# A bias row made in the first stage of a decoder kernel, its inputs loaded through ScalarE's queue

## Chip, cores and metric

The kernel runs on all 8 cores of one Trainium2 chip. The metric is the device time of one execution, in microseconds, of the slowest core. Before the change the median of three runs is 311.81 us (311.5 to 312.95).

## What is computed

A decoder trunk of two layers over 512 tokens and 1024 features, in float32. Layer 0 is attention in which an indexer selects the keys, layer 1 a causal convolution; each is followed by a squared-ReLU MLP. The change concerns the attention of layer 0, and in it the relative bias on the logits. The reference, cut to that:

```python
proj = h @ w_in
c_q, c_kv, k_idx, w_idx = jnp.split(proj, [D_CQ, D_CQ + D_CKV, D_CQ + D_CKV + IDX_DIM], axis=-1)
...
score = jnp.einsum('bqh,bqhs->bqs', wi, jax.nn.relu(jnp.einsum('bqhd,bsd->bqhs', qi, k_idx)))
_, idx = lax.top_k(score, k_sel)                      # 128 keys for each query
logits = jnp.einsum('bqhc,bqkc->bqhk', ql, kv).astype(jnp.float32)
bias = rel_bias[t5_bucket(t[None, :, None] - idx)]    # by the distance of query and key alone
logits = logits + jnp.moveaxis(bias, -1, 2).astype(jnp.float32)
p = jax.nn.softmax(logits, axis=-1)
```

## The kernel before

Each core owns 64 rows and computes 32 more as a halo, 96 in all, against all 512 keys. There is no traffic between the cores. The order on each engine is written out by hand: `program` has one block for each engine (`sp`, `pool`, `act`, `dve`, `pe`), each runs its instructions in order, and semaphores join them.

The bias depends only on the distance of query and key, so the kernel makes one short row of it for each head: `relb` (32 buckets x 16 heads) times `onehot` (32 x 319, 1 where a distance falls into a bucket) gives 16 x 319 values in PSUM. The reader finds the steps of this row as follows.

- SP loads, in this order: eight feature tiles of the first inputs (L260, one DMA each, with the token features and the rows of `w_in` for 128 features), `wqidx`, `caus`, `relb` (L264), `onehot` (L265), `own_x`, `wuq`, `vec`, `wuk`, `wuv`, then the weight chunks 0, 1 and 2 by `load` (L274).
- PE multiplies `relb` and `onehot` at L941 into bank 0, once the heads before have been read from that bank (`sc_relu` 7). This stands behind the index scores and the transposes of `factors` (L937) and ahead of the sums of L945 and L947.
- ScalarE copies the row to `revs` (L387) and writes it to DRAM as `rev_dram` (L389).
- SP waits for that write (`rev_out`, L279) and then loads the skewed bands (L281): 96 rows x 16 heads x 224 values, each row of the band one value further along the row in DRAM. Behind it come the weight chunks from 3 on. Chunks from 10 on wait for places in the ring of 18 that the attention still uses (`slot_free`, L239).
- POOL subtracts the bands from the logits, head by head (L335), VectorE adds the selection's mask and takes the maximum (L656), ScalarE takes the exponentials (L428).

The first stage works feature tile by feature tile. For tile k, VectorE scales the weights by the gains (L597), ScalarE squares the features (L359), and VectorE adds up these squares (L603); VectorE takes up the weights of tile k before the squares of tile k - 1, and ScalarE's square k from 2 on waits for sums of VectorE. PE multiplies: two products for the latent queries (L876), two for the index keys (L881), and for the first three tiles at once the four products of the latent keys (`latent_keys`, L870), into banks 4 to 7. The latent keys of the other tiles come later, among the index scores and after them. The scores go to VectorE, which selects the 128 highest in 16 rounds (L644, L646). Meanwhile PE makes the query features (L894), the latent queries (L965) and the logits (L989).

The lines on PE around the bias row's matmul:

```python
            last.then_inc(scale_mm, 1)
            pe.wait_ge(rel_in, 32)
            pe.wait_ge(sc_relu, 7)
            pe.matmul(ps[0:HEADS, 0, 0:REV], relb, onehot, start=True, stop=True).then_inc(rev_mm, 1)

            pe.wait_ge(ksum_rdy, 1)
```

Of the kernel before, what the change touches and what calls it, by code (L numbers as in the profile page):

```python
# [7 lines left out]
ACT = mybir.ActivationFunctionType  # L8
# [6 lines left out]
HEADS, D_HEAD = 16, 64  # L15
# [18 lines left out]
KB = SEQ // P  # L34
# [3 lines left out]
REV = ROWS - 1 + BAND  # L38
# [15 lines left out]
CHUNKS = C_MLP1 + 8 * GROUPS  # L54
# [41 lines left out]
def program(nc, first_in, own_x, causal, vectors, rel_bias, buckets, w_qidx, w_uq, w_uk, w_uv,  # L96
            b_pw2, norm_final, weights, out):
    rev_dram = nc.dram_tensor("reversed_bias", (HEADS, REV), F32, kind="Internal")
    ctx = ExitStack()
    with ctx:  # L100
# [16 lines left out]
        ps = ctx.enter_context(nc.psum_tensor("ps", [P, 8, 512], F32))  # L117
# [34 lines left out]
        relb, onehot, revs = sc[0:NB, 3328:3344], sc[0:NB, 3344:3344 + REV], sc[0:HEADS, 3840:3840 + REV]  # L152
# [64 lines left out]
        def at(c):  # L217
            return ring[:, c % RING, :]
# [20 lines left out]
        def slot_free(sp, c):  # L239
            if c >= RING:  # L240
                sp.wait_ge(used, c - RING + 1)
            elif c >= EARLY + 6:

                sp.wait_ge(pv_mm, HEADS // 2)
            elif c >= EARLY + 2:

                sp.wait_ge(pt_mm, 4 * (c - EARLY - 1))
            elif c >= EARLY:

                sp.wait_ge(kT_mm, 1)  # L250
                sp.wait_ge(bias_added, HEADS)
# [3 lines left out]
        @block.sync  # L255
        def _(sp):
            for i, (first, end) in enumerate(X_PARTS):

                places = slice(G_PLACES + (SEQ + W_IN) * first if first else 0, G_PLACES + (SEQ + W_IN) * end)
                sp.dma_start(attn_a[:, 4096 - G_PLACES + places.start:4096 - G_PLACES + places.stop],  # L260
                             first_in[:, places]).then_inc(x_in[i], 16)
            sp.dma_start(wqidx[:, :, :], w_qidx).then_inc(wq_in, 16)
            sp.dma_start(caus, causal).then_inc(caus_in, 16)
            sp.dma_start(relb, rel_bias).then_inc(rel_in, 16)  # L264
            sp.dma_start(onehot, buckets).then_inc(rel_in, 16)  # L265
            sp.dma_start(x[:, :], own_x).then_inc(xo_in, 16)
            sp.dma_start(wuq[:, :, :], w_uq).then_inc(wuq_in, 16)
            sp.dma_start(vec[:, :], vectors).then_inc(vec_in, 16)
            sp.dma_start(wuk[:, :, :], w_uk).then_inc(wu_in, 16)
            sp.dma_start(wuv, w_uv).then_inc(wu_in, 16)  # L270

            def load(c):
                slot_free(sp, c)
                sp.dma_start(at(c), weights[c]).then_inc(ring_in[c % RING], 16)  # L274

            load(0)
            load(1)
            load(2)
            sp.wait_ge(rev_out, 16)  # L279
            skewed = bass.AP(tensor=rev_dram, offset=0, ap=[[1, ROWS], [REV, HEADS], [1, BAND]])  # L280
            sp.dma_start(band[:, :, :], skewed).then_inc(band_in, 16)  # L281
            for c in range(3, CHUNKS):
                load(c)
                if c == C_MLP0 + 12:

                    sp.wait_ge(x_rdy, len(PIECES))
                    sp.dma_start(bp2, b_pw2).then_inc(bias_in, 16)
                    sp.dma_start(nfin, norm_final.to_broadcast([OWN, D])).then_inc(nfin_in, 16)

            sp.wait_ge(y_rdy, 2)  # L290
            sp.dma_start(out, y).then_inc(out_done, 16)
            sp.wait_ge(out_done, 16)
# [45 lines left out]
        def _(act):  # L338
# [7 lines left out]
            def load_table(function):  # L346
# [2 lines left out]
                act.activation(small[:, 231:232], ones[:, 0:1], function).then_inc(table_rdy, 1)  # L349
                act.wait_ge(table_rdy, tables[0])  # L350

            tables = [0]
            act.wait_ge(const_rdy, 2)
            load_table(ACT.Exp)
            for k in range(KT):
                act.wait_ge(x_in[X_PART[k]], 16)
                if k >= 2:
                    act.wait_ge(ssum_add, max(k - 2, 1))
                act.activation(sqk[:, k % 2, :], xkT[:, k, :], ACT.Square, scale=(EPS / D) ** 0.5).then_inc(sqk_rdy, 1)  # L359
            act.wait_ge(cq_mm, 1)  # L360
            for n in range(2):
                act.activation(cqT[:, n, :], newest_first(ps[:, 2 + n, 0:ROWS]), ACT.Copy,
# [15 lines left out]
            for h in range(IDX_HEADS):  # L378
# [4 lines left out]
                if h == 3:  # L383
                    act.wait_ge(ksum_mm, 1)
                    act.activation(v4, ps[:, 3, 408:412], ACT.Copy).then_inc(ksum_rdy, 1)
            act.wait_ge(rev_mm, 1)
            act.activation(revs, ps[0:HEADS, 0, 0:REV], ACT.Copy).then_inc(rev_rdy, 1)  # L387
            act.wait_ge(rev_rdy, 1)
            act.dma_start(rev_dram.ap(), revs).then_inc(rev_out, 16)  # L389
            act.wait_ge(cqsum_mm, 1)  # L390
            act.wait_ge(ones_rdy, 2)
            act.activation(ss5[:, 0:4], ps[:, 3, 412:416], ACT.Copy).then_inc(stat_rdy, 1)
# [467 lines left out]
        def _(pe):  # L860
# [8 lines left out]
            def latent_keys(b, k):  # L869
                return pe.matmul(ps[:, 4 + b, 0:P], xkT[:, k, P * b:P * b + P], win[:, k, Q_COLS:W_IN], start=k == 0,  # L870
                                 stop=k == KT - 1)

            for k in range(KT):
                pe.wait_ge(win_rdy, k + 1)
                for n in range(2):
                    last = pe.matmul(ps[:, 2 + n, 0:ROWS], win[:, k, KW_COLS + P * n:KW_COLS + P * n + P],  # L876
                                     xkT[:, k, SEQ - ROWS:SEQ], start=k == 0, stop=k == KT - 1)
                if k == KT - 1:
                    last.then_inc(cq_mm, 1)
                for half in range(2):  # L880
                    last = pe.matmul(ps[0:KW_COLS, half, 0:256], win[:, k, 0:KW_COLS], xkT[:, k, 256 * half:256 * half + 256],  # L881
                                     start=k == 0, stop=k == KT - 1)
                    if k == KT - 1:
                        last.then_inc(kid_mm, 1)
                if k < EARLY_KEYS:
                    pe.wait_ge(ckvw_rdy, k + 1)
                    for b in range(KB):
                        latent_keys(b, k)

            def feature_tiles(bank, w, first, n, place=0):  # L890
# [45 lines left out]
            for b in range(KB):  # L936
                last = pe.transpose(ps[0:ROWS, 2, P * b:P * b + P], factors[:, b, :], ident[:, :])  # L937
            last.then_inc(scale_mm, 1)
            pe.wait_ge(rel_in, 32)
            pe.wait_ge(sc_relu, 7)  # L940
            pe.matmul(ps[0:HEADS, 0, 0:REV], relb, onehot, start=True, stop=True).then_inc(rev_mm, 1)  # L941

            pe.wait_ge(ksum_rdy, 1)
            for b in range(KB):
# [10 lines left out]
            feature_tiles(3, wuq, 4, 4).then_inc(qh_mm, 1)  # L955
            pe.wait_ge(wu_in, 32)
            pe.wait_ge(qh_rdy, 2)
            pe.wait_ge(rev_rdy, 1)
            pe.wait_ge(scaled, 1)
            for n in range(2):  # L960

# [302 lines left out]
            for half in range(2):  # L1264
                pe.wait_ge(dsq_rdy, half + 1)
                last = pe.matmul(ps[:, 5, 0:HALF * OWN], ones[:, :], dsq[:, HALF * OWN * half:HALF * OWN * (half + 1)],
                                 start=half == 0, stop=half == 1)
# [4 lines left out]
            for part in range(4):  # L1272
                pe.wait_ge(silu_rdy, 2 * part + 2)
                chunk_wait(pe, C_PW2 + part)
                for i in range(2):
                    k = 2 * part + i
# [90 lines left out]
```

## Time and profile before

| | us |
|---|---|
| median of 3 runs | 311.81 |
| lowest and highest run | 311.5, 312.95 |
| the profiled execution | 311.76 |
| its span, slowest core (0) | 310.0 |
| spans of all cores | 307.3 to 310.0 |
| PE busy, of the span | 293.9 (95%) |
| VectorE busy | 111.8 (36%) |
| ScalarE busy | 108.9 (35%) |
| POOL busy | 17.0 (5%) |
| DMA, mean rate | 302 GB/s |

Times in the views are microseconds from the start of the core's span. PE is TensorE, DVE VectorE, ACT ScalarE; SPq and ACTq are the queues on which SP and ScalarE issue DMAs. A line of a timeline has the start, the duration, engine, line, operation, what is written and read, how often, and in brackets how long the engine stood idle before it and what ended that. Matmuls overlap in the pipeline, so a group's duration can reach into the next.

### The profile page before, as it was taken

Reading aid. Unit: us, or ns where it says so; the run is one execution under the profiler, and the core shown is the slowest. Engines: PE = TensorE matmul, PEld = TensorE weight load, DVE = VectorE, ACT = ScalarE, POOL = GpSimd, SP = SyncE. Lnnn points to the kernel's source line nnn. Section 1 sums busy time; section 2 is a strip of 40 time slices with the busy share of each in tenths; the row PEclk is TensorE's granted clock in tenths of the full one; section 3 lists DMA queues with packets and bytes.
Section 4 is the critical chain, followed back from the end, with each engine's and each line's share of the span. In section 5 each row is a group of like instructions: output and inputs, shape, how many; then the busy total and the mean of one; then the engine's idle time right before and its main releaser. Section 6 shows DMA issues by size and latency. Waiting matters only on the chain.

```text
span 310.0 us, 5384 instructions; the slowest of 8 cores (307.3 to 310.0 us)
## 1 busy us (share of the span) xinstructions
PE 293.9 (95%) x2241; PEld 144.7 (47%) x2241; DVE 111.8 (36%) x277; ACT 108.9 (35%) x286; POOL 17.0 (5%) x36
## 2 busy tenths in 40 slices
PE   6989989999999999999999999999989999999990
PEld 5864952356643533534434436636474333333320
DVE  1667899868424000000000233878952300000004
ACT  2346367796701101200211013888835101101203
POOL 1004216320000000000000000000000000000000
PEclk9999999999999999999999999999999999999996
DMA  7999769999955999999999999999999999999901
GB/s 173 305 277 361 253 152 283 325 377 309 361 170 153 327 334 349 344 344 344 332 336 349 346 331 333 336 341 331 356 350 320 334 336 355 343 346 340 353 32 35
DMA packets 15483, 93.56 MB, mean 302 GB/s; under 512 B 1649, under 2 KB 3361, under 8 KB 5090
## 3 DMA queue, kind: packets, MB, share of 16 engines
q1 hardware_dynamic: 15426, 93.19, 89.9%
q8 instruction: 18, 0.29, 0.5%
q14 instruction: 7, 0.06, 0.1%
q10 hardware_dynamic: 32, 0.02, 0.0%
HBM read 92.92 MB, written 0.28 MB: 301 GB/s over the span
## 4 chain that ended last, share of the span: by engine, by line
PE 81%; ACT 8%; DMA 5%; DVE 3%; SPq 1%; issue 1%; DVEq 0%; ACTq 0%
PE ps L1015 44%; PE ps L1023 12%; ACT attn_b L517 5%; DMA ring<-w_qidx 5%; PE ps L989 4%; PE ps L979 2%; PE ps L1057 2%; PE ps L999 2%; PE ps L1239 2%; PE ps L894 2%; PE ps L917 2%; PE ps L870 2%; PE ps L1146 2%; PE ps L864 1%; SPq L260 1%
## 5 line engine op out<-in xcount | busy, mean ns | idle before, releaser
L1015 PE MATMUL ps<-ring,sc 128*64 128x512 f32 (+1 forms) x448 | 88.2, 536 | 1.0 <-issue 0.6
L1015 PE MATMUL ps<-ring,attn_b 128*64 128x512 f32 x256 | 56.5, 595 | 0.0
L1015 PEld LDWEIGHTS ps<-ring,sc 128*64 128x64 f32 x448 | 30.1, 136 | 47.4 <-issue 41.3
L1015 PEld LDWEIGHTS ps<-ring,attn_b 128*64 128x64 f32 x256 | 17.8, 137 | 34.7 <-issue 34.7
L464 ACT ACTIVATE attn_b<-ps 128x512 f32<-128x512 f32 x8 | 4.8, 597 | 80.2 <-PE ps L1015 61.8
L720 DVE SCALAR_TENSOR_TENSOR x<-ps,small,x 32x256 f32<-32x256 f32 x4 | 1.9, 481 | 78.6 <-PE ps L1023 78.5
L1023 PE MATMUL ps<-ring,sc 128*32 128x256 f32 (+1 forms) x576 | 26.8, 334 | 0.0
L517 ACT ACTIVATE attn_b<-sc,vec 128x64 f32<-128x64 f32 x96 | 24.4, 343 | 3.6 <-DVE sc L760 3.6
L1023 PEld LDWEIGHTS ps<-ring,sc 128*32 128x32 f32 x576 | 16.4, 110 | 13.1 <-issue 7.4
L845 DVE SCALAR_TENSOR_TENSOR x<-ps,small,x 64x512 f32<-64x512 f32 x2 | 1.5, 748 | 55.8 <-PE ps L1015 55.7
L455 ACT ACTIVATE sc<-x 96x1024 f32<-96x1024 f32 (+1 forms) x3 | 3.2, 1058 | 38.3 <-DVE x L726 21.1
L989 PE MATMUL ps<-attn_b 128*96 128x512 f32 x32 | 15.1, 610 | 0.9 <-ACT attn_b L419 0.9
L1239 PE MATMUL ps<-attn_b,ident 128*128 128x512 f32 x32 | 14.9, 604 | 0.6 <-ACT attn_b L517 0.6
L1023 PE MATMUL ps<-ring,attn_b 128*32 128x256 f32 x256 | 14.6, 380 | 0.0
L424 ACT ACTIVATE ring<-ps,small 96x512 f32<-96x512 f32 x16 | 10.9, 681 | 4.3 <-PE ps L989 4.3
L864 PE MATMUL ps<-ones 128*128 128x128 f32 x68 | 10.7, 313 | 1.7 <-POOL ident L299 1.7
L864 PEld LDWEIGHTS ps<-ones 128*128 128x128 f32 x68 | 9.8, 223 | 4.6 <-issue 2.9
L428 ACT ACTIVATE ring<-ring,small 96x512 f32<-96x512 f32 x16 | 11.4, 715 | 1.3 <-DVE small L656 1.3
L335 POOL TENSOR_TENSOR ring<-ring 96x224 f32<-96x224 f32 x16 | 10.5, 672 | 14.9 <-DMA ring<-reversed_bias 8.6
L644 DVE MAX8 small<-sc 96x8 f32<-96x512 f32 x16 | 11.1, 691 | 0.6
L474 ACT ACTIVATE attn_b<-ps 128x512 f32<-128x512 f32 x8 | 4.8, 597 | 17.5 <-PE ps L1149 10.5
L1023 PEld LDWEIGHTS ps<-ring,attn_b 128*32 128x32 f32 x256 | 7.9, 110 | 6.1 <-issue 1.3
(169 smaller groups left out, 314.4 us busy)
## 6 DMA issues: line engine op xcount, KB each, us to landing
ring<-weights SPq DMA_DIRECT2D x80, 1024.0 KB, 23.9
ring<-first_in SPq DMA_DIRECT2D x7, 484.0 KB, 10.2
ring<-reversed_bias SPq DMA_DIRECT2D x1, 1344.0 KB, 9.5
ring<-w_uq SPq DMA_DIRECT2D x1, 1024.0 KB, 18.4
ring<-w_qidx SPq DMA_DIRECT2D x1, 512.0 KB, 15.6
attn_b<-w_uk SPq DMA_DIRECT2D x1, 512.0 KB, 17.7
attn_b<-w_uv SPq DMA_DIRECT2D x1, 512.0 KB, 19.6
ring<-first_in SPq DMA_DIRECT2D x1, 492.0 KB, 5.4
```

The source lines that it names most:

```text
L335: pool.tensor_tensor(lg[:, h, NEAR:SEQ], lg[:, h, NEAR:SEQ], band[:, h, :], ALU.subtract).then_inc(bias_added, 1)
L424: act.activation(lg[:, h, :], ps[0:ROWS, 6 + h % 2, :], ACT.Copy, scale=r5[0:ROWS, 4:5]).then_inc(lg_rdy, 1)
L428: act.activation(lg[:, t, :], lg[:, t, :], ACT.Exp, scale=-1.0, bias=nmax[:, t:t + 1], accum_out=sums[:, t:t + 1]).then_inc(ex_rdy, 1)
L517: last = act.activation(act_taps[batch % ACT_PLACES][:, m, j, :], uT[:, 2 * g + m, i:i + OWN], ACT.Identity, scale=col(V_DW, TAPS * (2 * g ...
L644: dve.max(m8, score).then_inc(taken, 1)
L864: pe.matmul(ps[:, bank, 0:P], ones[:, :], ones[:, :], start=True, stop=True)
L870: return pe.matmul(ps[:, 4 + b, 0:P], xkT[:, k, P * b:P * b + P], win[:, k, Q_COLS:W_IN], start=k == 0, stop=k == KT - 1)
L894: last = pe.matmul(ps[:, bank, place + ROWS * t:place + ROWS * t + ROWS], w[:, k, f], cqT[:, k, :], start=k == 0, stop=k == 1)
L989: pe.matmul(ps[0:ROWS, 6 + h % 2, :], qlT[:, h, :], ckvT, start=True, stop=True).then_inc(lg_mm, 1)
L1015: mm = pe.matmul(ps[OWN * half:OWN * half + OWN, bank, 0:n], side, w[:, n * half:n * half + n], start=first, stop=last)
L1023: mm = pe.matmul(ps[HALO * q:HALO * q + HALO, bank, 0:n], side, w[:, n * q:n * q + n], start=first, stop=last)
L1239: pe.matmul(unit_sums(g), ident[:, :], batch, start=number == 0, stop=number == ACT_BATCHES).then_inc(batch_summed, 1)
```

## The change

- `relb` and `onehot` are loaded by ScalarE's queue, as its first two instructions, no longer by SP.
- PE multiplies them behind the index-key products of feature tile 0, into bank 7, after a wait for both transfers. The fourth latent key product of tile 0, which writes to bank 7 too, waits until the row has been copied.
- ScalarE copies the row and writes it to DRAM behind the square of tile 0.
- SP issues no weight chunk ahead of the bands: it waits for the row in DRAM right after `wuv`, loads the bands, and then all chunks in order.
- PE's wait for the copy ahead of the latent queries is dropped.

```diff
@@ sync
             sp.dma_start(caus, causal).then_inc(caus_in, 16)
-            sp.dma_start(relb, rel_bias).then_inc(rel_in, 16)
-            sp.dma_start(onehot, buckets).then_inc(rel_in, 16)
             sp.dma_start(x[:, :], own_x).then_inc(xo_in, 16)
...
-            load(0)
-            load(1)
-            load(2)
             sp.wait_ge(rev_out, 16)
             skewed = bass.AP(tensor=rev_dram, offset=0, ap=[[1, ROWS], [REV, HEADS], [1, BAND]])
             sp.dma_start(band[:, :, :], skewed).then_inc(band_in, 16)
-            for c in range(3, CHUNKS):
+            for c in range(CHUNKS):
                 load(c)
@@ scalar
+            act.dma_start(relb, rel_bias).then_inc(rel_in, 16)
+            act.dma_start(onehot, buckets).then_inc(rel_in, 16)
             tables = [0]
...
                 act.activation(sqk[:, k % 2, :], xkT[:, k, :], ACT.Square, scale=(EPS / D) ** 0.5).then_inc(sqk_rdy, 1)
+                if k == 0:
+                    act.wait_ge(rev_mm, 1)
+                    act.activation(revs, ps[0:HEADS, 7, 0:REV], ACT.Copy).then_inc(rev_rdy, 1)
+                    act.wait_ge(rev_rdy, 1)
+                    act.dma_start(rev_dram.ap(), revs).then_inc(rev_out, 16)
...
-            act.wait_ge(rev_mm, 1)
-            act.activation(revs, ps[0:HEADS, 0, 0:REV], ACT.Copy).then_inc(rev_rdy, 1)
-            act.wait_ge(rev_rdy, 1)
-            act.dma_start(rev_dram.ap(), revs).then_inc(rev_out, 16)
@@ tensor
                     if k == KT - 1:
                         last.then_inc(kid_mm, 1)
+                if k == 0:
+                    pe.wait_ge(rel_in, 32)
+                    pe.matmul(ps[0:HEADS, 7, 0:REV], relb, onehot, start=True, stop=True).then_inc(rev_mm, 1)
                 if k < EARLY_KEYS:
                     pe.wait_ge(ckvw_rdy, k + 1)
                     for b in range(KB):
+                        if k == 0 and b == KB - 1:
+
+                            pe.wait_ge(rev_rdy, 1)
                         latent_keys(b, k)
...
-            pe.wait_ge(rel_in, 32)
-            pe.wait_ge(sc_relu, 7)
-            pe.matmul(ps[0:HEADS, 0, 0:REV], relb, onehot, start=True, stop=True).then_inc(rev_mm, 1)
...
             pe.wait_ge(qh_rdy, 2)
-            pe.wait_ge(rev_rdy, 1)
             pe.wait_ge(scaled, 1)
```

## Rows read from the trace of the kernel before

**Rows 1.** Spans of the cores and their mean granted TensorE clock.

```profile
core 0: 310.0 us, clock 0.992
...
core 5: 309.8 us, clock 0.991
```

**Rows 2.** The page, part 4: shares of the chain that ended last, by engine.

```profile
PE 81%; ACT 8%; DMA 5%; DVE 3%; SPq 1%; issue 1%; DVEq 0%; ACTq 0%
```

**Rows 3.** Waits of PE, core 0, whole span: total us, times, longest us.

```profile
PE ps L894 <- DMA ring<-w_qidx: 0.3, 1, 0.3
```

**Rows 4.** Chain that ended last in order of time, core 0: start, us, what.

```profile
31.43 0.64 PE ps L941 x2
...
73.44 1.73 PE ps L1015 x8
```

**Rows 5.** Timeline of PE, core 0, first stage.

```profile
6.56 0.69 PE L876 MATMUL ps<-ring 128*128 128x96 f32 x4 [1.32 <-DVE ring L597]
...
7.95 1.05 PE L870 MATMUL ps<-ring 128*128 128x128 f32 x8
8.84 0.58 PE L876 MATMUL ps<-ring 128*128 128x96 f32 x4
...
19.06 0.69 PE L876 MATMUL ps<-ring 128*128 128x96 f32 x4 [0.58 <-DVE ring L597]
...
20.93 2.02 PE L894 MATMUL ps<-sa,ring 128*128 128x96 f32 x16 [0.32 <-DMA ring<-w_qidx]
```

**Rows 6.** Timeline of PE, core 5, first stage.

```profile
6.90 1.17 PE L876 MATMUL ps<-ring 128*128 128x96 f32 x4 [1.47 <-DVE ring L597]
...
10.89 0.58 PE L876 MATMUL ps<-ring 128*128 128x96 f32 x4
...
21.70 2.00 PE L894 MATMUL ps<-sa,ring 128*128 128x96 f32 x16
```

**Rows 7.** Timeline of ScalarE and its DMA queue, core 0.

```profile
0.72 1.28 ACT L349 ACT_TABLE_LOAD   x1 [0.72 <-PEq L1359]
...
7.61 0.63 ACT L359 ACTIVATE sc<-ring 128x512 f32<-128x512 f32 x1 [0.80 <-DMA ring<-first_in]
...
32.11 0.43 ACT L387 ACTIVATE sc<-ps 16x319 f32<-16x319 f32 x1 [1.37 <-PE ps L941]
32.56 0.35 ACTq L389 DMA_DIRECT2D reversed_bias<-sc  x1
...
61.74 0.71 ACT L428 ACTIVATE ring<-ring,small 96x512 f32<-96x512 f32 x1
```

**Rows 8.** Timeline of VectorE, core 0.

```profile
9.51 0.58 DVE L597 TENSOR_SCALAR ring<-ring 128x328 f32<-128x328 f32 x2 [1.31 <-DMA ring<-first_in]
10.01 0.68 DVE L603 TENSOR_TENSOR sc<-sc 128x512 f32<-128x512 f32 x1
11.54 0.59 DVE L597 TENSOR_SCALAR ring<-ring 128x328 f32<-128x328 f32 x2 [0.84 <-DMA ring<-first_in]
...
58.69 0.69 DVE L656 CUSTOM_DVE_ANT_0 ring<-ring,sc 96x512 f32<-96x512 f32 x1
```

**Rows 9.** DMA issues, core 0: number, size, median us from issue to landing.

```profile
ring<-reversed_bias SPq DMA_DIRECT2D x1, 1344.0 KB, 9.5
...
ring<-first_in SPq DMA_DIRECT2D x1, 492.0 KB, 5.4
...
sc<-buckets SPq DMA_DIRECT2D x1, 39.9 KB, 15.2
reversed_bias<-sc ACTq DMA_DIRECT2D x1, 19.9 KB, 6.3
```

**Rows 10.** Busy by stretch, core 0: engines (instructions), granted clock, DMA share, GB/s.

```profile
15.00:20.00 5.00, 4.42 (x27) 3.20 (x26) 3.36 (x9) 1.81 (x4) 0.00 (x0) 1.00 0.92 283
```

**Rows 11.** Timeline of SP's DMA issues, core 0.

```profile
10.90 5.17 SPq L274 DMA_DIRECT2D ring<-weights  x3
```

**Rows 12.** Timeline of POOL, core 0.

```profile
61.06 0.68 POOL L335 TENSOR_TENSOR ring<-ring 96x224 f32<-96x224 f32 x1 [3.73 <-ACT ring L424]
```

## The prediction

> **What bounds the kernel now.** I began with the cores: core 0 sets the time and core 5 is 0.2 us behind it, so a gain on core 0 alone is worth 0.2 us [rows 1]. The profiled execution took 311.76 us around a span of 310.0, so 1.76 us lie outside the span; it stands 0.05 us below the median of the three runs (311.81), and I sum against 311.76. The shares of the chain that ended last give PE 81% and DMA 5% [rows 2], and in the list of what PE waited for only one releaser of eleven is a DMA, w_qidx with 0.3 us [rows 3]. No row there is a weight chunk. Transfers of weights that start earlier or later are therefore not the question; the question is what PE's own order of instructions looks like up to the logits. The chain in order of time has the old bias row's matmul (L941) on it with 0.64 us [rows 4].
>
> Then PE's timeline of the first stage on core 0 [rows 5]. PE starts feature tile 0 at 6.56, its early latent keys at 7.95, tile 1 at 8.84, and from then on finds work until the last tile: it stands idle 0.58 us before that one, and 0.32 us more before L894, for w_qidx. So 0.90 us are free on core 0 ahead of 20.93. On core 5 there is none: its first tile ran from 6.90 to 10.89, 3.99 us against 2.28 on core 0, with matmuls of the same form at 1.17 instead of 0.69 us, and L894 follows at 21.70 with no idle time noted [rows 6].
>
> **The change part by part.** *The matmul of L941 leaves its place.* Behind it stand, in order, the sums of L945 and L947, the rest of the latent keys, the query features and the latent products, all on PE's chain, so its 0.64 us come off everything up to the logits [rows 4]. Is something else then last? The exponentials start at 61.74 on ScalarE behind a logits copy that PE releases [rows 7], while VectorE's first masked row starts at 58.69 and lasts 0.69 [rows 8]: 2.36 us of slack, 1.7 afterwards. The chain of top-k rounds does not become the bound. Term: -0.64.
>
> *ScalarE's copy and DMA issue leave theirs* (0.43 and 0.35 us, [rows 7]). ScalarE waited before and after them for PE, so this is in the first term already. Cost or gain of its own: 0; the cover is PE's stream, and without it 0.78 us would count.
>
> *The matmul goes behind the first feature tile.* Two instructions, 0.64 us at the price of L941. On core 0 PE comes to the last tile 0.64 - 0.58 = 0.06 us late, and that vanishes in the 0.32 us for w_qidx. Term on core 0: 0. On core 5 nothing absorbs it: +0.64, and at the pace that its first tile had (1.17 / 0.69 = 1.7 times) +1.09.
>
> *PE waits there for the inputs* (32 on rel_in). Behind that wait stand the whole of the first stage's matmuls. PE gets there at 7.95 on core 0 [rows 5]. ScalarE's first instruction starts at 0.72, and at 0.35 us an issue both transfers are out by 1.42 [rows 7]. How long the second takes is not shown. Lower bound: what the very first transfer takes, 5.4 us, so 6.8. The only transfer that ScalarE's queue carried took 6.3 us [rows 9], beside a busy queue of SP's: 7.7. Upper bound: what onehot took at its old place, 15.2 us, all of it behind SP's earlier transfers: 16.6, a stall of 8.7 us. I take 6.3, the row of the same queue and of about the same size (19.9 against 39.9 KB): no stall, with 0.2 us to spare. This is the narrowest step of the prediction.
>
> The Trainium skill ("DMA: Bandwidth & Descriptors", section "Issuing engines are not separate DMA queues") says that transfers of several issuing engines run on the same 16 DMA engines and interleave, and that a second issuer saves only issue time. By that the inputs would share the engines with tiles 0 and 1 and not overtake them. No run here shows the two queues together at the start; the sum by the row is no stall, by the rule a landing anywhere up to that of tile 1 or 2, which is the rival below.
>
> *42 KB move ahead of the first inputs* (onehot's 39.9 and relb's 32x16 floats). At the 283 GB/s of the stretch 15 to 20 us [rows 10] that is 0.15 us later for the last tile and for w_qidx. Bounds: 0, if they fit between other packets, and 0.70, if SP's first transfer stands behind both issues. Core 0's L894 starts when w_qidx lands: +0.15.
>
> *PE waits for the copy before the fourth latent key of tile 0.* The copy takes 0.43 us, the three keys before it about 0.67 (three quarters of the 0.89 from 7.95 to 8.84): hidden. ScalarE's second square moves: matmul to 8.65, copy to 9.08, issue to 9.46, so it starts near 9.5 instead of 7.61 and ends at 10.1. VectorE adds it then, near 10.2 instead of 10.01, is done by 10.9 at 0.68, and that is before it takes up tile 3 at 11.54 [rows 7, 8]: 0. If the inputs were later by more than the 0.6 us left there, VectorE would scale tile 3 late, too, but PE, late by the same, has it in time.
>
> *SP issues two transfers fewer, then waits for the row before any weights.* Queued behind the wait are the bands and all chunks. The row leaves ScalarE at 9.5 and lands near 15.8 at 6.3 us; the bands need 9.5 more [rows 9] once the queue is free. The three chunks that SP had issued from 10.90 on [rows 11] come behind them. PE first uses a chunk at 73.44 [rows 4], over 40 us later than all that: 0 from this, and as little from earlier bands, since POOL's additions were released by logits copies, not by the bands, when the exponentials began [rows 12].
>
> Sum on core 0: -0.64 + 0 + 0.15 = -0.49, a span of 309.5. On core 5: -0.64 + 0.64 (to 1.09) = 0 to +0.45, 309.8 to 310.25. The slowest core stays near 309.8: **311.5 us** with the 1.76 around it. That is 0.1% below before, and about 0.5%, 1.56 us, is what a measurement of this kernel can tell from no change.
>
> **The rivals.** *The inputs come late and PE stalls in tile 0; slower.* The place is the wait on rel_in; from a landing at 7.95 on PE stands still on core 0, and from 8.85 on (0.90 of slack used, 0.64 paid and 0.64 gained) the kernel is slower. If onehot lands with tile 2, which VectorE took up at 9.51 [rows 8], the stall is 1.56 us. PE would then have stood still about as long as core 5 did before its first matmul (1.47), after which tile 0 cost that core 3.99 - 2.28 = 1.71 us more [rows 5, 6]; core 0 stood still 1.32 us without that loss, so it is a risk, not a rule. 1.56 + 0.64 + 1.71 - 0.90 - 0.64 = +2.4: **314.1 us**. For it: onehot took 15.2 us before. Against: there it was issued behind nine large transfers, here with the first. The Trainium skill's rule of interleaving, cited above, speaks for a part of this. A landing as at the old place would give 8.7 + 0.64 - 0.90 - 0.64 = +7.8, 319.6. Chance 0.14 together.
>
> *The wait on the bands was worth more than the chain tells; faster.* Every core gains the 0.64, and the ordering behind it, 7 chunks that came after the bands, pulls PE's later stages forward. For it: SP issued nothing from 16.07 (10.90 + 5.17, [rows 11]) until the row had landed at 38.9 (32.56 + 6.3, [rows 7, 9]). Against: none of PE's waits is for a chunk [rows 3]. Without a further 0.9 us from there the time is 311.76 - 0.64 = **311.1**, which is still no change; beyond 0.5% 0.05.
>
> *The change only trades places.* Core 5's account holds for whichever core sets the time: the matmul is paid in the first stage and saved later, and the first transfers start up to 0.70 us late: 310.25 + 0.70 + 1.76 = **312.7**. For it: core 5 has no idle time. Against: most of core 0's first stage has. Chance 0.25.
>
> **How the numbers follow.** Forecast 0.56, trade 0.25, late inputs 0.14, more gain 0.05. Within 0.5% are the first two and no others, 0.81; faster has 0.05 and slower 0.14. The range goes from 311.1 less the 0.3 by which the lowest run lies under the median, 310.8, to the trade's 312.7 and the same 0.3, **310.8 to 313.0**; it leaves out the late inputs and the larger gain.
>
> **What would show it.** Right: on ScalarE two issues near 0.7; rel_in landed before PE's early keys, with no idle time on PE ahead of the early keys of tile 0; L945's sums and everything to the logits about 0.5 us earlier on core 0; w_qidx landing 0.1 to 0.2 us later; bands landed before 40 us and no PE wait on a chunk. Wrong: idle time on PE in tile 0 that ends with a DMA of onehot, slow matmuls after it, an idle time before the last tile that is gone; or, the other way, stages behind 75 us that get shorter.

## The result, and the profile after

The kernel became slower: a median of 314.86 us against 312.84 us for the kernel before in the same set of runs. The ratio is 1.0061 with a 95% interval of 1.004 to 1.0082; from the 311.81 us shown at the top this makes some 313.7. The forecast of 311.5 us within 310.8 to 313.0 was wrong, and so was "within 0.5%", though for that the interval reaches down to 0.4%. The comparisons, and the counts of cores below, leave out every execution that is over 1.5% above the fastest of its kernel or has one die behind the other at a lower clock, and the three profiled executions with twelve warm-up products are among these.

The profiled execution took 314.86 us. First the cores of the kernel after (span, mean granted clock), against [rows 1]:

```profile
core 0: 307.7 us, clock 0.992
core 1: 312.2 us, clock 0.991
core 2: 307.8 us, clock 0.996
core 3: 313.1 us, clock 0.992
core 4: 307.4 us, clock 0.992
core 5: 311.6 us, clock 0.992
core 6: 311.8 us, clock 0.994
core 7: 307.5 us, clock 0.995
```

The cores fall into two groups. Four end at 307.4 to 307.8 us, earlier than all but one core before (307.3 to 310.0); the other four end 1.6 to 3.1 us after the slowest core of before. No mean over the cores tells this, and the metric is the slowest. Next, PE's timeline on core 0, one of the quick ones, against [rows 5]:

```profile
5.23 0.82 PE L874 MATMUL ps<-ring 128*128 128x96 f32 x4
5.89 1.03 PE L879 MATMUL ps<-ring 128*72 128x256 f32 x4
6.85 0.71 PE L885 MATMUL ps<-sc 32*16 32x319 f32 x2
7.48 1.16 PE L868 MATMUL ps<-ring 128*128 128x128 f32 x8
8.48 0.58 PE L874 MATMUL ps<-ring 128*128 128x96 f32 x4
...
20.44 2.02 PE L898 MATMUL ps<-sa,ring 128*128 128x96 f32 x16 [0.53 <-DMA ring<-w_qidx]
```

L885 is the bias row's matmul at its new place. It takes 0.71 us, PE did not stand idle for its inputs, and PE still comes to the query features (L898) 0.53 us ahead of w_qidx. The same on core 3, the slowest, against [rows 6]:

```profile
6.14 1.17 PE L874 MATMUL ps<-ring 128*128 128x96 f32 x4 [0.70 <-DVE ring L595]
7.10 1.91 PE L879 MATMUL ps<-ring 128*72 128x256 f32 x4
8.94 1.24 PE L885 MATMUL ps<-sc 32*16 32x319 f32 x2
10.11 2.07 PE L868 MATMUL ps<-ring 128*128 128x128 f32 x8
11.98 1.01 PE L874 MATMUL ps<-ring 128*128 128x96 f32 x4
12.78 1.91 PE L879 MATMUL ps<-ring 128*72 128x256 f32 x4
14.48 1.11 PE L868 MATMUL ps<-ring 128*128 128x128 f32 x8
15.44 0.58 PE L874 MATMUL ps<-ring 128*128 128x96 f32 x4
...
24.07 2.00 PE L898 MATMUL ps<-sa,ring 128*128 128x96 f32 x16
```

Of core 5 before, [rows 6] leave these out:

```profile
7.86 1.91 PE L881 MATMUL ps<-ring 128*72 128x256 f32 x4
9.57 1.49 PE L870 MATMUL ps<-ring 128*128 128x128 f32 x8
...
13.07 0.58 PE L876 MATMUL ps<-ring 128*128 128x96 f32 x4
```

Compare the durations on core 3 with those on core 0 line by line: 1.91 for 1.03, 1.24 for 0.71, 2.07 for 1.16, 1.01 for 0.58. PE runs at about half pace from 6.14 until near 14.5 us, through tiles 0 and 1, and after 6.14 no idle time is noted. Cores 1 and 6 look the same. I read this pace as TensorE's lower level, 1.2 GHz, although the column of the granted clock says 1.00 there: a core's column shows 1.00 until its first record of the clock. Durations of equal forms have to be compared instead; in an execution below the column does show 0.50, with the same 2.08 and 1.01 us. The time of the first record, which in these traces is one at full clock, tells when the half pace ends: 14.60 us on core 3, 13.10 and 14.68 on cores 1 and 6, 4.9 to 7.3 on the other five; before, 10.46 on core 5 and 4.9 to 7.3 on the other seven.

From 6.14 to tile 2 core 3 needs 9.30 us. Before, core 0 needed 4.45 (6.56 to 11.01), and core 5, then the only core at half pace through its index keys, 6.17 (6.90 to 13.07). From tile 2 to the query features core 3 takes 8.63 us (15.44 to 24.07), and so did core 5 before (13.07 to 21.70): its loss lies ahead of tile 2. L898 starts at 24.07, 3.14 us later than L894 on core 0 before [rows 5].

ScalarE's queue and engine on core 3, against [rows 7]:

```profile
0.73 0.43 ACTq L347 DMA_DIRECT2D sc<-rel_bias  x1
1.18 0.44 ACTq L348 DMA_DIRECT2D sc<-buckets  x1
...
10.22 0.43 ACT L359 ACTIVATE sc<-ps 16x319 f32<-16x319 f32 x1 [3.83 <-PE ps L885]
10.68 0.32 ACTq L361 DMA_DIRECT2D reversed_bias<-sc  x1
```

Its DMA issues (number, KB, median us from issue to landing), against [rows 9]:

```profile
ring<-reversed_bias SPq DMA_DIRECT2D x1, 1344.0 KB, 22.3
...
sc<-buckets ACTq DMA_DIRECT2D x1, 39.9 KB, 6.8
reversed_bias<-sc ACTq DMA_DIRECT2D x1, 19.9 KB, 6.0
sc<-rel_bias ACTq DMA_DIRECT2D x1, 2.0 KB, 4.1
```

onehot landed 6.8 us after its issue at 1.18, at 7.98; PE wanted it at 8.94. On core 5 PE was there first and stood idle 0.58 us for it. It then stood idle 1.09 us for w_qidx, so without the first wait the second would have been longer: the 0.58 us cost nothing in the end. Core 5 ended at 311.6 at full pace from tile 1 on. Of its 3.9 us behind core 0, 2.36 are there at L898, where both waited for w_qidx (22.80 against 20.44); 1.5 more come with a wait of the kind shown below. The bands landed 22.3 us after an issue near 16.7 (10.68 + 6.0), at 39.0.

The longest wait of PE on core 3 behind its first products, whole span, against [rows 3]:

```profile
PE ps L1015 <- issue: 1.2, 1, 1.2
```

No wait is for a chunk. This one stands at 207 us and ends with nothing that the profile shows; core 0 had the like before, 0.56 us at 204.03. What it costs is seen from the query features to the end of the span. Before, this took 288.0 to 288.1 us on five cores and 288.25 on core 7, and 289.0 to 289.1 on cores 0 and 6, which have such a wait; after, it takes 287.2 us on five cores and 288.8 to 289.0 on cores 1, 3 and 5, which have one. So behind the first stage the change saves 0.84 us, and the wait costs 1.0 us before and 1.5 to 1.8 after. For core 3 against core 0 of before that makes 3.14 - 0.84 + 0.80 = 3.1 = 313.1 - 310.0. Without these waits the slowest core of before would be core 5 at 309.8 and of after core 6 at 311.8, 2.0 us apart.

### The profile page after: what moved, and what is told of

It reads as the page before. It is cut to its first block, busy times and chain, and to the rows that moved or that the text cites. A ratio compares the mean times of both kernels' runs of the same rounds, so it can differ in the third digit from the quotient of the medians.

```text
span 313.1 us, 5382 instructions; the slowest of 8 cores (307.4 to 313.1 us)
## 1 busy us (share of the span) xinstructions
PE 297.7 (95%) x2241; PEld 147.4 (47%) x2241; DVE 112.3 (36%) x277; ACT 108.8 (35%) x286; POOL 17.9 (6%) x36
## 4 chain that ended last, share of the span: by engine, by line
PE 85%; ACT 8%; DVE 3%; DMA 2%; issue 1%; DVEq 0%; ACTq 0%
PE ps L1015 44%; PE ps L1023 12%; ACT attn_b L515 5%; PE ps L989 4%; PE ps L879 3%; PE ps L868 3%; PE ps L979 2%; PE ps L1057 2%; PE ps L999 2%; PE ps L1239 2%; PE ps L921 2%; PE ps L898 2%; DMA ring<-first_in 2%; PE ps L1146 1%; PE ps L874 1%
## 5 line engine op out<-in xcount | busy, mean ns | idle before, releaser
L1015 PE MATMUL ps<-ring,sc 128*64 128x512 f32 (+1 forms) x448 | 88.4, 536 | 1.6 <-issue 1.2
L1015 PE MATMUL ps<-ring,attn_b 128*64 128x512 f32 x256 | 56.5, 595 | 0.0
L1015 PEld LDWEIGHTS ps<-ring,sc 128*64 128x64 f32 x448 | 30.2, 136 | 48.1 <-issue 41.9
L1015 PEld LDWEIGHTS ps<-ring,attn_b 128*64 128x64 f32 x256 | 17.8, 137 | 34.7 <-issue 34.7
L862 PE MATMUL ps<-ones 128*128 128x128 f32 x68 | 10.9, 317 | 1.7 <-POOL ident L294 1.7
L422 ACT ACTIVATE ring<-ps,small 96x512 f32<-96x512 f32 x16 | 10.9, 681 | 4.3 <-PE ps L989 4.3
L330 POOL TENSOR_TENSOR ring<-ring 96x224 f32<-96x224 f32 x16 | 11.4, 715 | 14.1 <-ACT ring L422 13.9
L654 DVE CUSTOM_DVE_ANT_0 ring<-ring,sc 96x512 f32<-96x512 f32 x16 | 10.9, 709 | 0.0
## 6 DMA issues: line engine op xcount, KB each, us to landing
ring<-first_in SPq DMA_DIRECT2D x7, 484.0 KB, 10.9
ring<-reversed_bias SPq DMA_DIRECT2D x1, 1344.0 KB, 22.3
```

The lines of the kernel that those rows point to most:

```text
L330: pool.tensor_tensor(lg[:, h, NEAR:SEQ], lg[:, h, NEAR:SEQ], band[:, h, :], ALU.subtract).then_inc(bias_added, 1)
L422: act.activation(lg[:, h, :], ps[0:ROWS, 6 + h % 2, :], ACT.Copy, scale=r5[0:ROWS, 4:5]).then_inc(lg_rdy, 1)
L654: dve.tensor_tensor_reduce(lg[:, t, :], lg[:, t, :], score, 1.0, 3e38, ALU.add, ALU.min, nmax[:, t:t + 1]).then_inc(nm_rdy, 1)
L862: pe.matmul(ps[:, bank, 0:P], ones[:, :], ones[:, :], start=True, stop=True)
L1015: mm = pe.matmul(ps[OWN * half:OWN * half + OWN, bank, 0:n], side, w[:, n * half:n * half + n], start=first, stop=last)
```

## Experiments

The expectations speak of three theories. **A**: with the matmul of few rows and columns (32 x 16) in tile 0, a core that is at half pace there stays so for longer. **B**: the loss is the matmul's time in the first stage alone. **C**: the new order of the transfers does it. Besides the ratio to before I count the cores above 311 us in the compared executions, as the slow group of the profile was: 17 of 64 after, and before 5 of 208, 3 of 200 and 1 of 112 beside the three sets below. A core can also get there by a fall of the clock later on (the last experiment shows one). In the profiled executions the cores with such a fall have a mean granted clock of 0.988 or less, all others 0.990 or more, since the half pace ahead of the first record does not enter the mean. So a second count takes only cores above 311 with a mean clock of 0.990 or more: 15 of 64 after, and before 4 of 208, 3 of 200 and 1 of 112.

**The matmul alone, put into the kernel before.** Same 32 x 16 and 319 values, in three matmuls, result unused; nothing else of the change.

```diff
+                if k == 0:
+                    for first, end in ((0, 128), (128, 256), (256, REV)):
+                        pe.matmul(ps[0:HEADS, 7, first:end], ones[0:NB, 0:HEADS], ones[0:NB, 0:end - first], start=True, stop=True)
```

> The kernel before with three small matmuls more behind the index-key products of tile 0: 32 rows by 16 columns of the array, 319 columns in all, as many as the bias row's matmul, on constants, with nothing to wait for; their result is not used. The old matmul stays at its place. Theory A (a matmul on a small part of the array, among the first tile's, keeps the cores that are still at the slow pace there longer): in the profile two or more cores show matmuls of tile 1 at about 1.0 us per group of L876 instead of 0.58, and the slowest core ends 1.5 to 3 us later, ratio to before 1.005 to 1.010. Theory B (only the time that the matmul takes and the wait for its inputs count): +0.64 at most and nothing on cores with idle time ahead of the last tile, ratio 1.000 to 1.002. Theory C (the inputs on ScalarE's queue or the order of the weights): nothing of either is here, ratio 1.000.

Ratio 1.0081 (1.0054 to 1.0109), 11 of 48 cores above 311, 10 of them with a mean clock of 0.990 or more. A expected two or more cores with a slow tile 1 in the profile; it has one, core 5, the slowest with 311.8 us, and no long "issue" wait at L1015 on any core. PE's timeline on core 5:

```profile
5.94 1.17 PE L876 MATMUL ps<-ring 128*128 128x96 f32 x4 [0.50 <-DVE ring L597]
...
8.74 1.24 PE L887 MATMUL ps<-ones 32*16 32x128 f32 x6
9.91 2.07 PE L870 MATMUL ps<-ring 128*128 128x128 f32 x8
11.78 1.01 PE L876 MATMUL ps<-ring 128*128 128x96 f32 x4
...
15.14 0.58 PE L876 MATMUL ps<-ring 128*128 128x96 f32 x4
```

The pattern of core 3, without one moved transfer; the first clock record is at 14.21. C is not needed.

**The same matmuls, on all rows and columns** (128 x 128, as many instructions and as many values streamed):

```diff
-                        pe.matmul(ps[0:HEADS, 7, first:end], ones[0:NB, 0:HEADS], ones[0:NB, 0:end - first], start=True, stop=True)
+                        pe.matmul(ps[:, 7, first:end], ones[:, :], ones[:, 0:end - first], start=True, stop=True)
```

> As the run with three small matmuls, but on all 128 rows and 128 columns of the array; 319 columns again, so the same time. Result not used. Theory A: the slow stretch is no longer than before, at most one core in eight passes 10 us with slow matmuls, ratio 1.000 to 1.003. Theory B: the same as the small ones, both within 0.1% of each other. Theory C: 1.000.

Ratio 1.0018 (0.9988 to 1.0048), 4 of 88 cores, 1 with a mean clock of 0.990 or more. The intervals of the two do not overlap, though the large matmuls take, if anything, a little longer (0.78 against 0.71 us on cores at full pace). B falls. Cores 0 and 6 were at half pace when these matmuls came, one core more than A expected; core 6:

```profile
6.22 1.17 PE L876 MATMUL ps<-ring 128*128 128x96 f32 x4 [0.78 <-DVE ring L597]
...
8.89 1.38 PE L887 MATMUL ps<-ones 128*128 128x128 f32 x6
10.06 1.47 PE L870 MATMUL ps<-ring 128*128 128x128 f32 x8
11.36 0.58 PE L876 MATMUL ps<-ring 128*128 128x96 f32 x4
```

Here tile 1 begins at full pace; with the small shape it was 1.01. The first clock records of the two cores are at 10.42 and 10.79.

**The change, with the bias matmul padded** by zeros to 128 rows and 128 columns (three memsets on VectorE):

```diff
-                    pe.matmul(ps[0:HEADS, 7, 0:REV], relb, onehot, start=True, stop=True).then_inc(rev_mm, 1)
+                    pe.wait_ge(pads, 3)
+                    pe.matmul(ps[:, 7, 0:REV], sc[:, 3328:3456], sc[:, 3456:3456 + REV], start=True, stop=True).then_inc(rev_mm, 1)
```

> The changed kernel with relb and onehot padded by zeros to 128 rows and relb to 128 columns, so that the bias row's matmul stays where the change put it, with its wait for the inputs, but is issued over the whole array. Theory A, if rows and columns issued are what counts: slow stretches as before the change, ratio to the kernel before 0.998 to 1.002. Theory A, if zeros don't count as work: as the changed kernel, 1.005 to 1.008. Theory B and C: as the changed kernel, 1.005 to 1.008.

Ratio 1.0027 (1.0002 to 1.0052), above A's 0.998 to 1.002; 5 of 88 cores, 3 with a mean clock of 0.990 or more. By the ratios about half of the loss of 0.6% is gone, though the interval overlaps the change's (1.004 to 1.0082); by the times it is more: the compared executions have medians of 312.2 us here and 314.8 for the change, and before has 311.8 and 312.7 beside them. On both cores at half pace (3 and 5) tile 1 began at 0.58.

**The change, with the matmul behind tile 2.** Queue, inputs and SP's order stay as changed; the fourth latent keys of tiles 0 to 2 follow the copy, and the row and the bands move later.

```diff
-                if k == 0:
+                if k == 2:
                     pe.wait_ge(rel_in, 32)
                     pe.matmul(ps[0:HEADS, 7, 0:REV], relb, onehot, start=True, stop=True).then_inc(rev_mm, 1)
```

> The changed kernel with the bias row's matmul behind tile 2 instead of tile 0 (the copy behind the square of tile 2; the three early latent keys of block 3 go behind it). Inputs, queue, order of the weights and the amount of work are those of the changed kernel. Theory A: on nearly all cores PE is at the fast pace by then, ratio to before 0.997 to 1.002, and no core shows slow matmuls beyond about 11 us. Theory B: the wait for the inputs is gone, the time of the matmul isn't, 1.003 to 1.006. Theory C: as the changed kernel, 1.005 to 1.008.

Ratio 1.0013 (0.9995 to 1.003), 1 of 88 cores. C falls: the inputs' queue and SP's order are as in the change, and most of the loss is gone. Two cores were at half pace in tile 0 here as well, and at full pace when the matmul came (0.71).

**The change, with the three chunks ahead of SP's wait again:**

```diff
+            load(0)
+            load(1)
+            load(2)
             sp.wait_ge(rev_out, 16)
...
-            for c in range(CHUNKS):
+            for c in range(3, CHUNKS):
```

> The changed kernel with the weight chunks 0 to 2 issued ahead of SP's wait for the row, as before the change; the matmul stays behind tile 0. Theory A: nothing of the loss comes from there, ratio as that of the changed kernel, 1.005 to 1.009. Theory C: the loss comes from the order of the weights, 0.999 to 1.003.

Ratio 1.0053 (1.003 to 1.0077), 9 of 64 cores, 8 with a mean clock of 0.990 or more: as slow as the change within the intervals, so the order of the chunks is not the cause. Its core 6 has clock records in the stage. PE's timeline:

```profile
7.34 0.69 PE L877 MATMUL ps<-ring 128*128 128x96 f32 x4 [1.90 <-DVE ring L598]
7.86 1.03 PE L882 MATMUL ps<-ring 128*72 128x256 f32 x4
8.82 0.88 PE L888 MATMUL ps<-sc 32*16 32x319 f32 x2
9.63 2.08 PE L871 MATMUL ps<-ring 128*128 128x128 f32 x8
11.49 1.01 PE L877 MATMUL ps<-ring 128*128 128x96 f32 x4
...
14.22 0.58 PE L877 MATMUL ps<-ring 128*128 128x96 f32 x4
```

and its windows (busy and count of PE, PEld, DVE, ACT, POOL, then granted clock, DMA share, GB/s):

```profile
6.00:9.20 3.20, 1.86 (x10) 1.06 (x10) 1.17 (x4) 0.63 (x1) 0.00 (x0) 1.00 0.98 283
9.20:12.60 3.40, 3.40 (x15) 2.91 (x14) 1.77 (x5) 1.61 (x4) 0.00 (x0) 0.50 0.99 317
12.60:16.00 3.40, 3.40 (x25) 2.90 (x24) 3.07 (x7) 1.85 (x4) 0.00 (x0) 1.00 1.05 301
```

The clock fell from 2.4 to 1.2 GHz near 9.2, while the small matmul ran (0.88, between 0.71 and 1.24), and rose near 12.6. PE had stood idle 1.90 us before 7.34 and not at all from there to the fall. The Trainium skill ("TensorE: Matmul & The Clock Gate", section "HAM oscillation — how this bites in real kernels") puts falls of the clock down to idle gaps of PE. By that the gap that ended 1.9 us ahead of this fall could have caused it, and on this one core nothing here tells the gap and the matmul apart; in the pair of extra matmuls above only the shape differs, and the time with it.

**The same matmuls on 128 rows x 16 columns, and on 32 rows x 128 columns,** to part the two sides of the shape:

```diff
-                        pe.matmul(ps[0:HEADS, 7, first:end], ones[0:NB, 0:HEADS], ones[0:NB, 0:end - first], start=True, stop=True)
+                        pe.matmul(ps[0:HEADS, 7, first:end], ones[:, 0:HEADS], ones[:, 0:end - first], start=True, stop=True)
```

```diff
+                        pe.matmul(ps[:, 7, first:end], ones[0:NB, :], ones[0:NB, 0:end - first], start=True, stop=True)
```

> The kernel before with three matmuls more behind the index-key products of tile 0, as in the run with three small ones, but on all 128 rows and still only 16 columns of the array, 319 columns streamed. Result not used. If what counts is the columns of the array that are used, as with the small ones: ratio 1.005 to 1.010. If the rows are what counts, as with the wide ones: 1.000 to 1.003. If it is the product of both (16/128 against 1/32), in between, 1.002 to 1.008. Theory B: 1.002, as both.

> As that, on 32 rows and all 128 columns of the array. If the columns count: as the wide ones, 1.000 to 1.003. If the rows count: as the small ones, 1.005 to 1.010. If the product counts (1/4): in between, 1.002 to 1.006. Theory B: 1.002, as both.

Ratios 1.0067 (1.0014 to 1.0121, from five executions) and 1.0065 (1.0024 to 1.0106); cores above 311: 2 of 40 and 12 of 64, with a mean clock of 0.990 or more 1 of 40 and 8 of 64. The ratios do not tell them apart. The counts lean to the rows (32 of them are the worse case), but which side matters stays open. In the second profile no core was at half pace through tile 0; its two slowest, 312.6 and 313.7 us, had a fall of the clock at 21.9 and 23.5 us.

**The change, with the matmul behind the last tile,** in bank 3, ahead of PE's wait for w_qidx; copy and write follow on ScalarE.

```diff
-                if k == 0:
-                    pe.wait_ge(rel_in, 32)
-                    pe.matmul(ps[0:HEADS, 7, 0:REV], relb, onehot, start=True, stop=True).then_inc(rev_mm, 1)
...
+            pe.wait_ge(cqT_rdy, 2)
+            pe.wait_ge(rel_in, 32)
+            pe.matmul(ps[0:HEADS, 3, P:P + REV], relb, onehot, start=True, stop=True).then_inc(rev_mm, 1)
```

> The changed kernel with the bias row's matmul behind the last feature tile, where PE waits for w_qidx on most cores (0.32 us on core 0 before, 0.5 to 1.1 on three cores of the changed kernel); the copy follows the latent queries on ScalarE, the write to DRAM stands behind the squares of the keys. Theory A: no slow first tiles beyond those of the kernel before, and the 0.64 us at the old place are saved, half or more of them under the wait: ratio 0.997 to 1.000. Theory B: the same, 0.998 to 1.001. Theory C: as the changed kernel, 1.005 to 1.008.

Ratio 1.0004 (0.9978 to 1.0031), 1 of 88 cores. The loss is gone, and no gain is left; A had expected 1.000 at most, and B 1.001, so this run does not part them. Its profiled execution, 314.02 us and well above its median of 311.63, limits A: three cores were at half pace through tile 0. PE on core 2, with no small matmul there:

```profile
7.01 1.17 PE L873 MATMUL ps<-ring 128*128 128x96 f32 x4 [1.57 <-DVE ring L594]
7.97 1.91 PE L878 MATMUL ps<-ring 128*72 128x256 f32 x4
9.68 1.92 PE L867 MATMUL ps<-ring 128*128 128x128 f32 x8
11.38 1.01 PE L873 MATMUL ps<-ring 128*128 128x96 f32 x4
...
14.40 0.58 PE L873 MATMUL ps<-ring 128*128 128x96 f32 x4
```

Half pace reaches into tile 1 without it, too; the first clock record is at 13.12. The small matmul makes such a stretch longer; it is not its only origin. Core 2 ended at 310.9 us. The slowest, core 5 with 312.2, had a second stretch at a granted clock of 0.50, from 24.5 to 27.9 us.

**Four more warm-up matmuls.** PE's run of products on `ones` ahead of tile 0 goes from 8 to 12, in the change, in before, and in the version with the matmul behind tile 2.

```diff
-PAUSES = {"first inputs": 8, "exponentials": 2,
+PAUSES = {"first inputs": 12, "exponentials": 2,
```

> The changed kernel with 12 instead of 8 matmuls on constants ahead of the first inputs, all 128 rows by 128 columns, so that PE works on until 6.3 to 7.2 us. Theory A: nearly all cores are at the fast pace before the bias row's matmul, so its place no longer matters; no core, or one at most, shows slow matmuls in tile 1, ratio to the kernel before 0.998 to 1.003, against 1.006 of the changed kernel. Theory B: the longer warm-up delays tile 0 on the cores whose inputs come early, as the changed kernel or slower, 1.006 to 1.009. Theory C (queue and order of the transfers): as the changed kernel, 1.006.

> The kernel before with the same 12 matmuls. Theory A: the one core in eight that had a slow first tile (3.99 us) loses that, so the slowest core is a little earlier or the same: ratio 0.997 to 1.001. Theory B and C: 1.000 to 1.003, by what the longer warm-up delays tile 0 on early cores.

> The kernel with the bias row's matmul behind tile 2, with the 12 matmuls. If both act by themselves, the cores lose the slow first tiles and keep what the kernel behind tile 2 gained on the median core (308.0 against 308.4 us): ratio to the kernel before 0.996 to 0.999. Theory B: as behind tile 2 alone or slower, 1.001 to 1.004.

Ratios 1.0026 (0.9994 to 1.0058), 1.0027 (0.9991 to 1.0062) and 0.9996 (0.9977 to 1.0015); 3 of 72, 2 of 48 and 0 of 72 cores. None of these five cores had a mean clock of 0.990 or more. In the change's profile the bias matmul then took 0.70 to 0.71 us on all eight cores, and the loss was no longer certain: that speaks for A. That before would gain a little was a miss. Each of the three profiled executions had one core whose mean granted clock was 0.970 to 0.974 and which took 314.4 to 315.8 us; in the change it is core 2, here with PE's line and the window:

```profile
21.71 3.67 PE L898 MATMUL ps<-sa,ring 128*128 128x96 f32 x16 [1.90 <-DMA ring<-w_qidx]
```

```profile
21.80:35.40 13.60, 13.60 (x40) 7.79 (x41) 5.84 (x10) 4.20 (x10) 2.44 (x5) 0.50 1.05 274
```

PE stood idle 1.90 us for w_qidx, then ran 13.6 us at 1.2 GHz. In the profiled executions the clock fell between 20 and 30 us on six cores: on these three, and on the three named above with 32 x 128 (two) and with the matmul behind the last tile (one). On each PE had stood idle 1.27 to 1.90 us for w_qidx, up to 1.9 us before the fall; other cores with up to 1.60 us kept their level. No version beat the kernel before by more than the uncertainty.

## Why the prediction was wrong

**The step that failed** is "The matmul goes behind the first feature tile", in its term for a core at half pace: +1.09. The profiled executions give it. Of every core whose first products took 1.17 and whose index keys of tile 0 took 1.91 us, the time from tile 0's start to tile 2's (the version with the matmul behind tile 2 is left out, since its tiles hold one product less):

| in tile 0 | cores | us | mean | first clock record at |
|---|---|---|---|---|
| no bias matmul | before 5; behind last tile 2, 5, 6 | 6.17; 7.39, 6.88, 6.45 | 6.72 | 10.46; 13.12, 10.87, 10.98 |
| 32 x 16 | after 1, 3, 6; extra 5 | 8.64, 9.30, 8.88; 9.20 | 9.00 | 13.10, 14.60, 14.68; 14.21 |
| 128 x 128 | extra 0, 6; padded 3, 5 | 6.81, 7.32; 7.10, 7.34 | 7.14 | 10.42, 10.79; 10.85, 10.97 |
| 128 x 16 | extra 1 | 7.49 | | 10.58 |

The term was 9.00 - 6.72 = +2.28, not +1.09: the matmul itself at half pace (1.17 us to the next start on core 3), and behind it about as much again in full-size products that stay at half pace. The prediction had priced the first part and put the second at nothing. A matmul of full size costs +0.42, less than its own duration. With 2.28, and 0.84 for the old place, the prediction's sum for core 5 becomes 309.8 - 0.84 + 2.28 = 311.2 us, or 313.0 with the 1.76 around it. Core 6 after, slow in this way and without the wait at 207 us, closes against core 5 before: it starts tile 0 0.16 us later and takes 2.71 more to tile 2, the same 8.63 from there and 0.86 less behind it, which makes 309.8 + 2.0 = 311.8, its span. The second half of the error is that the sum took core 5 for one case: one core in before's profile was at half pace through its index keys, three were after, and the slowest of eight sets the time. Nothing here shows that the change made them more: in the ten profiled executions with eight warm-up products it is 15 of 80 cores, none to three in each. The cause "small matmul in tile 0" is shown by the pair of extra matmuls and by the two versions that move it away; that it acts through the longer stretch at half pace rests on the table's few cores, of which those with 32 x 16 are the four slowest.

**What held.** L941 left the chain, and its going saved 0.84 us behind the first stage where 0.64 was taken: the four quick cores end at 307.4 to 307.8. The inputs came in 6.8 us on core 3 where 6.3 was taken, and seven cores had no stall; the eighth had 0.58, which the wait for w_qidx took in. By the Trainium skill's rule of interleaving (the section that the prediction names) the landing could have slipped to that of tile 1 or 2. The 4.1 and 6.8 us, beside 4.9 for the first tile and a median of 10.9 for the others, lie at its early end. ScalarE's copy cost nothing: from tile 2 to the query features core 3 took the 8.63 us of core 5 before. The bands landed at 35 to 39 us on six cores ("before 40") and at 41 to 42 on cores 1 and 5, and no chunk was late. The +0.15 us for w_qidx can't be told from the spread: where PE waited for it, L894 started at 19.3 to 21.5 us before, and L898 at 20.4 to 22.8 after.

**The rivals.** "The inputs come late" gives 314.1 and its direction came true, but by another way: it made the slow tile a consequence of a stall for the inputs, and the three cores at half pace had none. "The change only trades places" had the right place, a core without slack that pays in tile 0 what it gains later, at half the price, and put the rest, up to 0.70 us, on transfers, which the run with the matmul alone does not need. "The wait on the bands was worth more" has nothing for it.

**Open.** What holds a core at half pace through its first tile. All 15 such cores had also run the whole warm-up at half pace (3.78 us) and stood idle 0.38 to 1.65 us before tile 0; no core that found its inputs there was among them, but 23 others stood idle too, and were not. Open, too, are which side of the matmul's shape matters, and the "issue" waits of 0.5 to 1.2 us near 206 us, which sit on two cores before (0, 6) and on three after (1, 3, 5), cost what the section on the result gives, and were not tested.

## What to carry to other kernels

In this kernel a matmul that fills little of the array was not priced by its duration where TensorE had not yet settled at its upper level: look at the first products of every core, compare equal forms, and put such a matmul behind that stretch, or where PE waits anyway. What strikes one core in eight is the rule for the time of the slowest core, so a term that "holds on core 5" belongs into the sum and not into a side case. A step that leaves the critical chain is worth little if its new place is on the chain of another core.

## Not expected of the hardware

With as many matmuls and as many values streamed, 128 x 128 cost 0.18% (interval down to nothing) and 32 x 16 cost 0.81%. And the clock fell later, too: 13.6 us at a granted clock of 0.50 from 21.8 us on, behind 1.90 us without work, on a core whose first tile ran at full pace throughout; that one fall made this core the slowest at 314.5 us.
